# Sparse attention in a two-block transformer kernel: squares, roots and scaling of all four token tiles moved ahead of the rotation, two buffers for the sines, and a new order of turns

**Profile.** The page is one execution under the profiler, slowest core; times in us unless marked ns, Lnnn a source line. Parts: engine busy times, 40 slices in busy tenths (PEclk is TensorE's granted clock), DMA queues, the critical chain, the costliest instruction groups (busy, mean ns, idle before and its releaser), DMA issues. The chain is left out here.

```text
span 3743.6 us, 43164 instructions
## 1 busy us (share of the span) xinstructions
PE 3494.3 (93%) x17900; PEld 2809.5 (75%) x17900; DVE 1913.4 (51%) x2897; ACT 1397.2 (37%) x1940; POOL 436.0 (12%) x217
## 2 busy tenths in 40 slices
PE   8999996998999999999997989999999998699995
PEld 6888786875788888887786856888777665578884
DVE  4343444675443444343626764434335333389995
ACT  3222443642321232123444524312244333277772
POOL 1000332000000000002321000000131000122222
PEclk9999998996999999999998969999998989799997
DMA  4443210000223222222100002222221211499994
GB/s 172 148 139 114 79 68 1 1 23 23 90 90 108 90 100 92 100 92 88 71 24 1 24 1 79 90 103 90 102 90 46 79 46 45 184 362 409 407 408 150
DMA packets 65986, 414.61 MB, mean 111 GB/s; under 512 B 6912, under 2 KB 11136, under 8 KB 22272
## 3 DMA queue, kind: packets, MB, share of 16 engines
q1 hardware_dynamic: 63488, 403.46, 28.8%
q0 software_dynamic: 2304, 8.39, 0.6%
HBM read 375.13 MB, written 36.70 MB: 110 GB/s over the span
## 5 line engine op out<-in xcount | busy, mean ns | idle before, releaser
L344 DVE TENSOR_TENSOR w_lo<-ring,w_hi 128x2048 fp32r<-128x2048 f32 x146 | 334.4, 2292 | 869.0 <-ACT w_hi L340 869.0
L340 ACT ACTIVATE w_hi<-ring 128x2048 fp32r<-128x2048 f32 x146 | 280.1, 1920 | 1001.9 <-PE bank L469 584.6
L469 PE MATMUL bank<-x_hi,w_lo 128*128 128x512 f32 x1344 | 533.5, 397 | 0.0
L469 PE MATMUL bank<-x_hi,w_hi 128*128 128x512 f32 x1344 | 527.3, 392 | 0.0
L469 PE MATMUL bank<-x_lo,w_hi 128*128 128x512 f32 x1344 | 524.2, 390 | 0.0
L469 PEld LDWEIGHTS bank<-x_lo,w_hi 128*128 128x128 f32 x1344 | 252.3, 188 | 62.2
L469 PEld LDWEIGHTS bank<-x_hi,w_lo 128*128 128x128 f32 x1344 | 252.3, 188 | 58.0
L469 PEld LDWEIGHTS bank<-x_hi,w_hi 128*128 128x128 f32 x1344 | 252.3, 188 | 54.5
L513 PE MATMUL bank<-h_hi,w_hi 128*128 128x512 f32 x704 | 274.0, 389 | 0.0
L513 PE MATMUL bank<-h_hi,w_lo 128*128 128x512 f32 x704 | 274.0, 389 | 0.0
L513 PE MATMUL bank<-h_lo,w_hi 128*128 128x512 f32 x704 | 273.8, 389 | 0.0
(11 more groups left out here) (562 smaller groups left out, 6988.2 us busy)
## 6 DMA issues: line engine op xcount, KB each, us to landing
ring<-slots SPq DMA_DIRECT2D x238, 1024.0 KB, 4.8
arena<-slots SPq DMA_DIRECT2D x92, 1024.0 KB, 8.4
x_rows<-v_first SPq DMA_DIRECT2D x23, 512.0 KB, 6.7
xn<-x_rows SPq DMA_DIRECT2D x23, 512.0 KB, 8.3
y_rows<-xn SPq DMA_DIRECT2D x23, 512.0 KB, 8.8
x_aside<-xT SPq DMA_DIRECT2D x3, 2048.0 KB, 6.3
xT<-x_aside SPq DMA_DIRECT2D x3, 2048.0 KB, 9.0
xT<-x_t SPq DMA_DIRECT2D x2, 1024.0 KB, 10.4
```

The lines of the kernel that those rows point to most:

```text
L340: e.activation(w_hi[:, k % 2, :], ring[:, k % RING, :], ACT.Copy).then_inc(*act.step(("hi", k)))
L344: e.tensor_tensor(w_lo[:, k % 2, :], ring[:, k % RING, :], w_hi[:, k % 2, :].bitcast(F32), ALU.subtract).then_inc(*dve.step(("slot", k)))
L469: made = e.matmul(bank[b + f][:, :], w.rearrange("p (k n) -> p k n", k=KC)[:, c, f * P:(f + 1) * P], (x_hi, x_lo)[part][:, c, :], start=c ...
```

**Starting point.**

| what | value |
|---|---|
| median of 3 runs | 3742.98 us (3742.59 to 3748.95) |
| the profiled execution | 3745.36 us, of which the span of the profile is 3743.6 us |
| PE busy | 3494.3 us, 93% of the span |
| DVE, ACT, POOL busy | 1913.4, 1397.2, 436.0 us |
| strands of layer 0 | 390 to 946 us of the span |
| strands of layer 1 | 1735 to 2291 us of the span |

**Computes.**

```
def dsa_attention(pa, q_norm, k_norm):
    q, k, v, qi, ki, wi = split_cols(pa, ATT_SPLITS)
    q = rope(rms_norm(q.reshape(B, L, ATT_HEADS, HEAD_DIM), q_norm), pos)
    k = rope(rms_norm(k.reshape(B, L, ATT_KV_HEADS, HEAD_DIM), k_norm), pos)
    qi = rope(qi.reshape(B, L, IDX_HEADS, IDX_DIM), pos)
    ki = rope(ki[:, :, None, :], pos)[:, :, 0]
    ...
        logits = jnp.einsum('bqhd,bsd->bqhs', qib, ki)
        score = jnp.einsum('bqhs,bqh->bqs', jax.nn.relu(logits), wib)
        _, idx = lax.top_k(score, n_sel)          # n_sel = 128
        ...                                        # softmax attention over the chosen keys
```

**Patch.** Strand s is cut in three. First, for each tile, keys and squares on ACT and the sums on DVE, one turn a tile; the squares go to two buffers of their own in `S.other`, and need only the projections of q and k (`P_ATT + 4 + t // 2`) instead of the last projection. Then one root on ACT and one reciprocal on DVE for all four tiles together, and scaling and gain for each tile, one turn a tile. Then, for each tile, cosines, sines, sum and transposes. The sines have two buffers, the second over the rows 0 to 3 of `mixed`, which the projections read until their end; POOL therefore waits for the last projection at tile 0, and for the sum of tile t-2 at tile t. POOL now does all four tiles' sines before the unit matrices of strand r's second part. TURNS has new contents: it is the whole order of the four strands in both layers.

```
             S.late = A.take(2 * 20 * HD)
-            S.work, S.other = S.late[:, 0:20 * HD], S.late[:, 20 * HD:40 * HD]
+            S.other = S.late[:, 20 * HD:40 * HD]
+            S.work = [S.late[:, 0:20 * HD], flat(mixed[:, 0:4, :])[:, 0:20 * HD]]
+            S.squares = [S.other[:, n * 640:(n + 1) * 640] for n in range(2)]
...
     def dsa_pe(e, S):
+            for _ in range(2 * NT):
+                yield
...
     def dsa_act(e, S):                      # in the loop over tiles, after the keys
-                if t:
-                    e.wait_ge(*dve.at("rotated", l, t - 1))
-                e.wait_ge(*act.at("in", l, P_LAST))
-                e.activation(S.work[:, 0:640], S.tok[:, t, 0:640], ACT.Square).then_inc(*act.step(("head_sq", l, t)))
-                e.wait_ge(*dve.at("head_sum", l, t))
-                e.activation(S.stat[:, t, :], S.stat[:, t, :], ACT.Sqrt, bias=eps[:, 0:1], scale=1.0 / HD).then_inc(
-                    *act.step(("head_root", l, t)))
+                e.wait_ge(*act.at("in", l, P_ATT + 4 + t // 2))
+                if t >= 2:
+                    e.wait_ge(*dve.at("head_sum", l, t - 2))
+                e.activation(S.squares[t % 2], S.tok[:, t, 0:640], ACT.Square).then_inc(*act.step(("head_sq", l, t)))
+                yield
+            e.wait_ge(*dve.at("head_sum", l, NT - 1))
+            e.activation(flat(S.stat), flat(S.stat), ACT.Sqrt, bias=eps[:, 0:1], scale=1.0 / HD).then_inc(
+                *act.step(("head_root", l)))
+            for t in range(NT):
+                yield
...
-        def dsa_pool(e, S, first, end):
+        def dsa_pool(e, S):
...
+                if t == 0:
+                    e.wait_ge(*act.at("in", l, P_LAST))
+                if t >= 2:
+                    e.wait_ge(*dve.at("rotated", l, t - 2))
...
     def dsa_dve(e, S):
+                yield
+            e.wait_ge(*act.at("head_root", l))
+            e.reciprocal(flat(S.stat), flat(S.stat)).then_inc(*dve.step())
+            for t in range(NT):
...                                          # scaling and gain, as before
+                yield
+            for t in range(NT):
                 own(e, dve)
                 if t:
                     e.wait_ge(*pe.at("rotated", l, t - 1, 2))
...                                          # cosines, then the sum with S.work[t % 2]
     def strands_pool(e, R, D_, S, N):
-            dsa_pool(e, S, 0, 1)
+            dsa_pool(e, S)
             identities_pool(e, ("rwkv", R.l), R, 1, [dve.at("T", ("rwkv", R.l), 6, 1)])
-            dsa_pool(e, S, 1, NT)
...
 TURNS = (
-    "p3 r p r p2 r p r2 p r4 p r5 p r d r2 d p r p r d r4 p3 r d2 r p r2 p d2 r p r d r p r2 p r p r "
+    "p2 r p r2 p r2 p r5 p r2 p r p3 r d p3 d p r d p d2 r2 d p r d p r p2 r2 p r4 p2 r2 s p r d s5 "
```

More of the change, by code:

```diff
@@ L1827, in attention_room @@
             S.rope = C("rope").rearrange("p (t n) -> p t n", t=NT)
-            S.w3, S.o3 = (x.rearrange("p (h d) -> p h d", d=HD) for x in (S.work, S.other))
+            S.w3 = [x.rearrange("p (h d) -> p h d", d=HD) for x in S.work]
+            S.o3 = S.other.rearrange("p (h d) -> p h d", d=HD)
             S.score, S.spare = over_tok.take(512), over_tok.take(512)
@@ L2039, in dsa_act @@
                 yield
-        def dsa_pool(e, S, first, end):
+        def dsa_pool(e, S):
             l = S.l
-            for t in range(first, end):
-                sin = S.rope[:, t, HD:2 * HD]
+            for t in range(NT):
+                sin, w3 = S.rope[:, t, HD:2 * HD], S.w3[t % 2]
                 e.wait_ge(*dve.at("head_norm", l, t))
                 e.wait_ge(*act.at("keys", l, t))
-                e.tensor_tensor(S.w3[:, :, 0:32], S.heads[:, t, :, 32:64], sweep(sin[:, 0:32], 20), ALU.mult).then_inc(
+                if t == 0:
+                    e.wait_ge(*act.at("in", l, P_LAST))
+                if t >= 2:
+                    e.wait_ge(*dve.at("rotated", l, t - 2))
+                e.tensor_tensor(w3[:, :, 0:32], S.heads[:, t, :, 32:64], sweep(sin[:, 0:32], 20), ALU.mult).then_inc(
                     *pool.step())
-                e.tensor_tensor(S.w3[:, :, 32:64], S.heads[:, t, :, 0:32], sweep(sin[:, 32:64], 20), ALU.mult).then_inc(
+                e.tensor_tensor(w3[:, :, 32:64], S.heads[:, t, :, 0:32], sweep(sin[:, 32:64], 20), ALU.mult).then_inc(
                     *pool.step(("sines", l, t)))
@@ L2055, in dsa_dve @@
                 e.wait_ge(*act.at("head_sq", l, t))
[L2056 to L2060, removed]
+                e.tensor_reduce(S.stat[:, t, :], S.squares[t % 2].rearrange("p (h d) -> p h d", d=HD), AX,
+                                ALU.add).then_inc(*dve.step(("head_sum", l, t)))
+                yield
+            e.wait_ge(*act.at("head_root", l))
+            e.reciprocal(flat(S.stat), flat(S.stat)).then_inc(*dve.step())
+            for t in range(NT):
                 own(e, dve)
@@ L2069, in dsa_dve @@
                     e.wait_ge(*pe.at("rotated", l, t - 1, 2))
+                else:
+                    e.wait_ge(*act.at("keys", l, NT - 1))
+                    e.wait_ge(*act.at("in", l, P_LAST))
                 e.tensor_tensor(S.o3, S.heads[:, t], sweep(S.rope[:, t, 0:HD], 20), ALU.mult).then_inc(*dve.step())
@@ L2072, in dsa_dve @@
                 e.wait_ge(*pool.at("sines", l, t))
-                e.tensor_tensor(S.other, S.other, S.work, ALU.add).then_inc(*dve.step(("rotated", l, t)))
+                e.tensor_tensor(S.other, S.other, S.work[t % 2], ALU.add).then_inc(*dve.step(("rotated", l, t)))
                 yield
```

**Outcome.** Faster: a run takes 2.4% less time than it did.

| kernel | median us | lowest to highest |
|---|---|---|
| before | 3744.22 | 3742.59 to 3748.95 |
| after | 3657.87 | 3639.74 to 3665.50 |

The changed kernel takes 0.9761 of the time before (95% interval 0.9730 to 0.9792). Its profiled execution took 3664.68 us with a span of 3662.9, 80.7 less than the span before. From a layer's first matmul of the projections (L958) to its output projection (L652) layer 0 takes 520.5 us instead of 555.5 and layer 1 514.4 instead of 557.1: 35.0 and 42.7 us. Only 3.0 us come from elsewhere.

A forecast was written before the change was run, and what follows sets the result against it. PE bound the kernel, losing 99.8 us a layer (length less busy time times clock). Losses of 7.1 + 4 + 8 + 12 + 35 = 66 save 34 a layer: 3743 - 68 = 3675 us, range 3625 to 3728.

The forecast's parts named there:

- the end: From query tile 3's selection on: 35 us lost a layer, 10 in the selection and 25 behind it, in chains.
- signs of being wrong: Sines near 2.8 us beside stretched additions; stretches at 0.50 in the first attention or behind the last selection, with waits there.
- first three stages: Projections, rotations and first query tile's attention: losses forecast 7.1, 4 and 8 us a layer, 42 together at worst.
- the middle: Selections and attention of query tiles 1 and 2: 12 us lost a layer, 8 at best, 28 at worst.
- Projections: Projection stretch: the 4.5 us wait at L1161 goes, loss 11.6 becomes 7.1 us a layer.
- Rotations: Rotation stretch: chain of 4.5 to 5.4 us a tile, not 13.4, filled with PE work; loss 33.2 becomes 4.
- POOL can be the one that waits: Rotations: POOL's sines run one tile ahead, so their 12 us needn't delay DVE; loss taken as 4, not 16.
- first rival: Rotations: POOL and DVE exclude each other on the path; 16 us lost a layer, 3699 us in all, chance 0.14.
- First attention: Query tile 0's attention, right behind the rotations and paced by ACT: 16 to 20 us long, 8 lost.
- Hand-over: Layer's end, PE's change to the output projection: its 8 us were said to stay.
- Late strands: End: strands r and d run late, so it loses 60 us instead of 35; 3725 us, chance 0.12.
- the slower case: First attention and end run at 0.50, engines' lists waiting for each other: 100 us lost, 3789 us, chance 0.09.

**Why the prediction was right, and where it was not.**

*The time.* 3675 was forecast and 3657.87 measured, inside the range. The losses were forecast at 66 us a layer and are 74 and 61. That these lie so near is in part luck: half of the sum is the end, whose mean of 35.9 us meets the forecast 35 for another reason than the one given. Two of the prediction's own signs of being wrong came as well: sines of 2.8 us beside stretched additions, and stretches at 0.50 behind the last selection. One of its sums is off: at their worst the first three stages and the middle lose 70 us, 39 more than in the forecast, not 29, and so more than the whole 34.

*Projections.* The wait at L1161 went, and only with the order: with the old one it stayed (4.6). 7.1 was too much: 3.1 and 1.5 us are lost.

*Rotations.* The mechanism held: chain halved and filled, 33.2 us lost before, 6.5 now, 4 forecast. Two steps of it fell. The second buffer of sines was said to take the sines out of the chain, and one buffer does as well. "POOL can be the one that waits" was at most half right: sine and addition take turns, and more than half of added POOL time came out on the path. That is the mechanism of the first rival, which priced it too high: it had all 12 us of sines delay DVE for a loss of 16, and 6.3 and 6.6 were lost. The tiles are 5.8 to 7.6 us apart where 5 to 6 were forecast.

*First attention and middle.* 8 and 12 were forecast, 7.9 and 11.2 measured in layer 0, 12.7 and 14.4 in layer 1. The first window also holds index scores of query tile 1, so it is 27 us long with 19 of useful work where 16 to 20 with 12 were forecast.

*End.* The selection came out as worked out: 48 and 45 us long where 50 was forecast, 38.7 us of PE's work in it (layer 0) for 40, a loss of 9.3 and 5.4 for 10. In what follows 25 was forecast and 36.4 and 20.6 are lost. The reason given was wrong: not chains that end late, since PE is busy for 59.2 of 61 us there, but its clock, and no step of the prediction had a busy PE at 0.50 outside of lists that wait.

*Hand-over.* "It stays" failed: 8 us became 3 and 4. Before, ACT and DVE split the output projection's weights when PE's last work was over; in the changed kernel's order these turns stand ahead of strand d's last. DVE's rows of it, of before and of after:

```profile
939.98 4.49 DVE L344 TENSOR_TENSOR w_lo<-ring,w_hi 128x2048 fp32r<-128x2048 f32 x2 [1.24 <-ACT w_hi L340]
```
```profile
899.97 2.29 DVE L344 TENSOR_TENSOR w_lo<-ring,w_hi 128x2048 fp32r<-128x2048 f32 x1 [2.46 <-ACT w_hi L340]
902.18 0.25 DVE L830 RECIPROCAL col<-col 128x16 f32<-128x16 f32 x1
902.34 2.23 DVE L344 TENSOR_TENSOR w_lo<-ring,w_hi 128x2048 fp32r<-128x2048 f32 x1
```

Not all of it is gained. L830 now stands behind the first of these turns on DVE, and PE waits 2.9 us for it at L809 in both layers, 7 us ahead of the hand-over, where before it waited 0.5 at most. The two waits together go from 8.0 us to 6.5.

*The sum.* The two layers gain 77.7 us where 68 were forecast. By the windows 64 of that are losses (25.6 and 38.6, with layer 0's losses before taken for both), 9 the hand-over, and the rest is within the uncertainty of the useful work. The median lies another 7 us below the profiled execution.

*The rivals.* Late strands and the slower case did not come: the end loses 45.7 and 26.0 us, not 60 or more. The slower case's mark, stretches at 0.50 behind the last selection, is there without its cause.

**What to carry to other kernels.**

Shorten a chain and give its engine's partners other work at the same place: here each alone gave about a third of the gain. Before a buffer is doubled, look whether the two engines that it would set free run side by side at all: rows of one shape with two lengths (1.53 and 2.8) say that they don't. Where one list of instructions takes three different times, compare stretches between two marks in the list, not whole executions, before an edit is called better.

**What the runs showed of the hardware.**

A sine on POOL and a 1280-column operation on DVE exclude each other both ways: 1.53 became 2.78 and 1.49 became 2.71 in the pair that met, and about 1.2 us is added to each. The Trainium skill ("SBUF — State Buffer", Who interferes with whom) says so of a DVE instruction with two SBUF inputs beside a GpSimd instruction that reads SBUF, for the whole instruction, and these rows agree.

PE's granted clock stayed at 0.50, its 1.2 GHz level, for 54.6 us in which PE was busy for 54.4, and the same instructions ran in other layers at 1.00 throughout. Their stretch took 69.7, 81.1 or 94.8 us, and in the layers with PE's gap of 1.55 us the fall stood right behind it ten times in twelve. In the two others, and in six of the ten, PE did the same at the same times for 15 us before. What makes it fall in one execution and not in the next was not found.
